# Weight pairs of an encoder layer on GpSimd's queue alone, side loads on SyncE's, sub-keys in one transfer

## The chip, the cores and the metric

The kernel runs on the 8 cores of one Trainium2 chip, each with one eighth of the 256 tokens (32 of its own) and with a copy of all weights to read. The metric is the device time in microseconds of the slowest core. The median of the kernel before is 1002.12 us over 3 runs (999.62 to 1003.45).

## What is computed

One encoder layer on x (256 tokens, 2048 columns, f32). Every matrix below is read once by every core:

```python
z = x @ w_in[l]                      # 2048 x 17920, split into a_gate_in, a_x, d_q, d_k, d_v, m_q, g
h = rg_lru_direction(xc, ..., False) + rg_lru_direction(xc, ..., True)   # xc = conv(a_x); scans over all tokens
br_a = gelu(a_gate_in) * h
br_d = diff_attention(q, k, v, lam, lam_init, diff_subln[l])
mkv = mem @ w_mem_kv[l]              # 256 memory tokens
br_m = memory_attention(m_q, mk, mv)
merged = gates[0] * (br_a @ w_branch_lru[l]) + gates[1] * (br_d @ w_branch_diff[l]) + gates[2] * (br_m @ w_branch_mem[l])
x = layer_norm(ALPHA * x + merged @ w_out[l], ln1_g[l], ln1_b[l])
# PEER: each token picks 16 experts in each of 8 heads by the best sums of two sub-key scores
s = einsum("thjc,hjnc->thjn", (x @ w_q), sub_keys)
y = sum over the 128 chosen experts of gate * gelu(x . u_table[e]) * v_table[e]
x = layer_norm(ALPHA * x + y, ln2_g[l], ln2_b[l])
```

## The kernel before

The weights are cut on the host into chunks of at most 128 partitions x 2048 f32 (1 MB) and laid one behind the other, in the order of use, in one tensor `stream`. That order, `ORDER`, is fixed by `chunk_order()`: chunk m is chunk m of every engine's program. First come 64 chunks for the memory queries, the gelu gate and the gates, mixed with the 16 chunks "ax" (a_x for all tokens; a chunk is a 128-column block); then the 16 chunks "k" with queries, memory keys, gates, the LRU branch and the memory values between them; then V, the branch products, `w_out` and, as the last 16 chunks, the PEER query weights "wq".

Two chunks that follow each other are one pair, and a pair is one transfer (2048, 1792 or 1536 KB). There are six buffers for pairs in SBUF (`raw_pair`, `PAIRS = 6`), each with its own semaphore `raw_in`. Pair q goes to buffer q mod 6, and may be loaded when PE has used both chunks of pair q - 6 (`pe_done`); function `load`, L335. An engine that issues a load waits for that first, in its own program, and everything behind it in that program waits too.

Who issues:

- SyncE (SP) issues the even pairs, on the hardware queue, and all side loads: `xoT` (the core's own tokens), `xT` (all tokens, 2 MB), eight loads of LRU gate weights `lru_w` (512 KB each, two places; L351, from the third on it waits for PE's products with the weights before, `lru_mm`), the rows of the memory tokens `rows_` (2 MB, over the LRU's tiles, waits for `summed`, L355), and the sub-keys `skT` (1 MB, over `xT`, waits for V's last chunk, L361). The sub-keys go in eight transfers, by `SK_SLICES = (15, 14, 13, 12, 11, 10, 9, 44)` partitions of 8 KB each. At the end SP stores the output (L367).
- GpSimd (POOL) issues the odd pairs on its software queue, mixed by hand with its share of the LRU: for each two ax chunks one `lru_square` (L397, waits for ScalarE's `decays`) and one `lru_select` of two instructions (L403, waits for VectorE's `scanned`). In its loop over m the load stands first, then the square (5 chunks behind the ax chunk), then the select (8 chunks behind).
- ScalarE issues two small loads at the start.

PE's program, for each chunk: wait for the pair, then either `wide` (ax and k, 16 products of 128x256, L972) or `narrow` (32 own tokens against 512 columns, L1006), then folding of narrow results (L1017) and the attention and LRU products at fixed m.

When the first half of "wq" is done, key scores (L1167) and VectorE's choice of experts give the first indices. From then on POOL gathers the experts' rows, 128 rows of 8 KB a transfer, 32 from u and 32 from v (L437), into the halves of the same six buffers. VectorE multiplies u's rows (L944), PE sums v's (L1191). A last layer norm ends the program.

## Time and profile before

| | us |
|---|---|
| median of 3 runs | 1002.12 |
| profiled execution | 1003.2 |
| span of its slowest core (first to last instruction) | 1001.3 |
| spans of the eight cores | 994.5 to 1001.3 |
| PE busy | 691.3 (69%) |
| VectorE busy | 288.3 (29%) |
| ScalarE busy | 169.8 (17%) |
| GpSimd busy | 139.7 (14%) |
| read from HBM | 328.66 MB |

The page's slices divide the span in 40 equal parts of 25 us. Their DMA line gives the mean busy share of the core's 16 DMA engines in tenths, so a share of one engine alone is 0.06. Every engine's busy time is a sum over stages with different limits; the stages are: ax and the LRU up to about 320 us, k and the memory attention to about 540, attention over all tokens, V and the branch products to about 700, w_out and wq to about 800, then the gathers.

### The profile page before, as it was taken

The page shows a single profiled execution, that of the slowest core. Times are in us where ns is not written, and L with a number is a line of the kernel's source. Part 1 is how long each engine was busy: PE and PEld are TensorE (multiplying, and loading weights), DVE is VectorE, ACT ScalarE, POOL GpSimd, SP SyncE. Part 2 cuts the span into 40 slices and gives each one's busy share as a digit, 9 for nine tenths or more (in the row PEclk, how much of TensorE's full clock was granted, in tenths as well). Part 3 has the DMA queues.
Part 4 walks back from the last instruction along what each step waited for, and adds up shares of the span by engine and source line. Part 5 has one row for each costly group of instructions (what it writes and reads, how often), then busy time and mean ns, then how long its engine had stood idle before and what let it go on. Part 6 is the DMA issues. An engine that isn't in the chain of part 4 may idle for free.

```text
span 1001.3 us, 10058 instructions; the slowest of 8 cores (994.5 to 1001.3 us)
## 1 busy us (share of the span) xinstructions
PE 691.3 (69%) x4208; PEld 399.2 (40%) x4208; DVE 288.3 (29%) x607; ACT 169.8 (17%) x321; POOL 139.7 (14%) x183
## 2 busy tenths in 40 slices
PE   1199698797999969999988986552646644333333
PEld 0066464564676747677656653110213220000000
DVE  3014243342344311202113210200003466444444
ACT  1004343144145101121000220100001120000001
POOL 1002022112121100001000000000000324232210
PEclk9699899798999979999989997775777765555555
DMA  9999999999999999999999999999999999999994
GB/s 277 334 329 332 334 337 339 334 321 337 342 337 333 314 330 341 341 339 342 335 337 335 341 341 338 340 285 336 342 344 338 337 338 330 336 338 332 335 340 169
DMA packets 29260, 329.58 MB, mean 329 GB/s; under 512 B 3327, under 2 KB 3487, under 8 KB 4767
## 3 DMA queue, kind: packets, MB, share of 16 engines
q0 software_dynamic: 18144, 192.95, 57.2%
q1 hardware_dynamic: 10879, 135.80, 40.4%
q8 instruction: 34, 0.56, 0.2%
q10 hardware_dynamic: 192, 0.19, 0.1%
q14 instruction: 11, 0.09, 0.0%
HBM read 328.66 MB, written 0.26 MB: 328 GB/s over the span
## 4 chain that ended last, share of the span: by engine, by line
DMA 55%; PE 39%; DVE 3%; issue 2%; POOL 1%; ACT 0%; SPq 0%; POOLq 0%; DVEq 0%; ACTq 0%
DMA raw<-in_stream 38%; PE ps L972 17%; DMA raw<-in_v,idx 17%; PE ps L1006 12%; PE ps L1017 3%; PE ps L1033 2%; PE ps L1191 1%; PE ps L1105 1%; PE ps L1133 1%; PE ps L1115 1%; PE ps L1079 1%; DVE raw L944 0%; PE ps L1088 0%; POOL dsq L403 0%; PE ps L1041 0%
## 5 line engine op out<-in xcount | busy, mean ns | idle before, releaser
L972 PE MATMUL ps<-xT,raw 128*128 128x256 f32 x1024 | 239.8, 394 | 46.0 <-DMA raw<-in_stream 46.0
L972 PEld LDWEIGHTS ps<-xT,raw 128*128 128x128 f32 x1024 | 200.0, 198 | 92.8 <-issue 36.8
L1191 PE MATMUL ps<-raw,smat 128*32 128x512 f32 x256 | 61.8, 1059 | 123.5 <-DMA raw<-in_v,idx 108.4
L1006 PE MATMUL ps<-raw,xoT 128*32 128x512 f32 x736 | 99.3, 615 | 14.8 <-DMA raw<-in_stream 14.8
L335 POOL DMA_DIRECT2D raw<-in_stream x62 | 34.0, 548 | 537.9 <-PE ps L1006 478.1
L454 ACT ACTIVATE quarters_<-ps 128x512 f32<-128x512 f32 (+3 forms) x71 | 39.7, 564 | 336.0 <-PE ps L1006 336.0
L944 DVE SCALAR_TENSOR_TENSOR raw<-raw,ps 128x2048 f32<-128x2048 f32 x32 | 73.1, 2286 | 79.8 <-DMA raw<-in_u,idx 75.6
L1017 PEld LDWEIGHTS ps<-fold,quarters_ 128*128 128x128 f32 (+1 forms) x528 | 67.3, 198 | 54.4 <-issue 40.1
L1191 PEld LDWEIGHTS ps<-raw,smat 128*32 128x32 f32 x256 | 6.5, 139 | 175.9 <-DMA raw<-in_v,idx 155.4
L1017 PE MATMUL ps<-fold,quarters_ 128*128 128x32 f32 (+1 forms) x528 | 73.2, 284 | 3.1 <-ACT quarters_ L454 3.1
L1006 PE MATMUL ps<-raw,merged 128*32 128x512 f32 x256 | 43.4, 826 | 31.7 <-DMA raw<-in_stream 24.9
L1006 PE MATMUL ps<-raw,qT 128*32 128x512 f32 x128 | 21.8, 815 | 36.3 <-DMA raw<-in_stream 31.5
L701 DVE COPY kT<-ps 128x256 f32<-128x256 f32 x16 | 6.8, 425 | 134.7 <-PE ps L972 134.7
L1006 PE MATMUL ps<-raw,mqT 128*32 128x512 f32 x192 | 31.1, 637 | 16.6 <-DMA raw<-in_stream 14.3
L437 POOL DMA_INDIRECT raw<-in_u,idx x32 | 30.0, 939 | 79.6 <-DVE raw L944 62.0
L403 POOL TENSOR_TENSOR dsq<-t_r,vec 128x512 f32<-128x512 f32 x16 | 26.3, 1656 | 86.3 <-DVE t_r L676 86.3
L652 DVE COPY axp<-ps 128x256 f32<-128x256 f32 x16 | 6.8, 426 | 108.7 <-PE ps L972 108.7
L437 POOL DMA_INDIRECT raw<-in_v,idx x32 | 29.9, 936 | 49.0 <-PE ps L1191 32.6
L1006 PEld LDWEIGHTS ps<-raw,xoT 128*32 128x32 f32 x736 | 18.1, 110 | 44.7 <-issue 43.8
L574 ACT ACTIVATE gl<-hdot 128x1 f32<-128x1 f32 x32 | 6.5, 203 | 160.5 <-DVE raw L944 160.5
L1006 PEld LDWEIGHTS ps<-raw,merged 128*32 128x32 f32 x256 | 9.7, 140 | 56.7 <-issue 46.1
L1033 PE MATMUL ps<-xc,lru_w 128*128 128x256 f32 x128 | 31.9, 392 | 0.0
(246 smaller groups left out, 580.6 us busy)
## 6 DMA issues: line engine op xcount, KB each, us to landing
raw<-in_stream SPq DMA_DIRECT2D x50, 2048.0 KB, 29.6
raw<-in_stream POOLq DMA_DIRECT2D x49, 2048.0 KB, 21.9
raw<-in_stream POOLq DMA_DIRECT2D x10, 1792.0 KB, 18.9
raw<-in_stream SPq DMA_DIRECT2D x8, 1792.0 KB, 25.7
raw<-in_stream SPq DMA_DIRECT2D x4, 1536.0 KB, 23.0
raw<-in_stream POOLq DMA_DIRECT2D x3, 1536.0 KB, 19.4
lru_w<-in_lru_w SPq DMA_DIRECT2D x8, 512.0 KB, 26.0
xT<-in_xT SPq DMA_DIRECT2D x1, 2048.0 KB, 33.4
```

What stands on the lines that cost most here:

```text
L335: eng.dma_start(raw_pair[q % PAIRS][:, 0:w], src).then_inc(raw_in[q % PAIRS], 16)
L403: last = pool.tensor_tensor(sel[:, b, :, :].rearrange("p d (t c) -> p d t c", c=CORES), hst[:, b, :, :].rearrange("p d (c t) -> p d t c", ...
L437: pool.indirect_dma_start(out=gathered_rows(m), out_offset=None, in_=t_in[table], in_offset=bass.IndirectOffsetOnAxis(ap=idx[:, n:n + 1], ...
L454: act.activation(quarters_[0:rows, n % 3, 0:cols], ps[bank][0:rows, 0:cols], ACT.Copy).then_inc(z_made, 1)
L944: dve.scalar_tensor_tensor(u_, u_, 1.0, xrep[:, :], ALU.mult, ALU.mult, accum_out=hdot[:, n:n + 1]).then_inc(dot_made, 1)
L972: last = pe.matmul(psW[w % 2][:, 0:TOK], weights[:, k, :], xT[:, k, :], start=k == 0, stop=k == KT - 1)
L1006: last = pe.matmul(ps[GROUPS[e][3]][OWN * k:OWN * (k + 1), 0:c.stop - c.start], stationary(fam, of, j, k), weights[:, k, c], start=first, ...
L1017: last = pe.matmul(psT[n % 2][:, b * OWN:(b + 1) * OWN], quarters_[0:rows_of(n), n % 3, b * P:(b + 1) * P], fold[0:rows_of(n), :], start=T ...
L1033: last = pe.matmul(psS[d][:, gate * TOK:(gate + 1) * TOK], lru_w[:, r % 2, ((2 * b + gate) * 2 + d) * P:((2 * b + gate) * 2 + d + 1) * P], ...
L1079: last = pe.matmul(psS[0][:, 0:MEM], qm[:, k, :], mT[:, t % 2, i * MEM:(i + 1) * MEM], start=k == 0, stop=k == KT - 1)
L1105: last = pe.matmul(psS[s % 2][:, k * P:(k + 1) * P], rows_[:, b, d0:d0 + P], pmT[:, b, :], start=b == 0, stop=b == 1)
L1191: last = pe.matmul(ps[BANK_N[0]][c * OWN:(c + 1) * OWN, :], smat[:, n % 2, :], gathered_rows(m)[:, c * WIDE:(c + 1) * WIDE], start=n == 0, ...
```

## The change

POOL issues every pair, in the order of the pairs. SP is left with the side loads. It has no loads of pairs with their waits between them any more, so each side load is issued as soon as its own wait allows; the lru_w loads from the second on also wait until the load before them has landed (`lru_in`). The sub-keys go in one transfer of 128 partitions.

```diff
-SK_SLICES = (15, 14, 13, 12, 11, 10, 9, 44)
...
                 if m in LRU_LOAD:
                     r = LRU_LOAD[m]
+                    if r >= 1:
+
+                        sp_.wait_ge(lru_in, 16 * r)
                     if r >= 2:
 
                         sp_.wait_ge(lru_mm, 2 * (r - 1))
...
                 if m == KEY_LOAD:
 
                     sp_.wait_ge(pe_done, V_END + 1)
-                    at = 0
-                    for rows in SK_SLICES:
-                        sp_.dma_start(skT[at:at + rows, :, :], t_in["skT"][at:at + rows]).then_inc(sk_in, 16)
-                        at += rows
-                if m % 4 == 1:
-                    load(sp_, m // 2)
+                    sp_.dma_start(skT[:, :, :], t_in["skT"]).then_inc(sk_in, 16)
...
         def _(pool):
-            for q in range(1, PAIRS, 2):
+            for q in range(PAIRS):
                 load(pool, q)
...
             for m in range(NCH):
-                if m % 4 == 1 and m > 1 and m // 2 + PAIRS - 1 < NCH // 2:
+                if m % 2 == 1 and m > 1 and m // 2 + PAIRS - 1 < NCH // 2:
 
                     load(pool, m // 2 + PAIRS - 1)
...
-                    pe.wait_ge(sk_in, 16 * len(SK_SLICES))
+                    pe.wait_ge(sk_in, 16)
```

SP's program from its start to the third load of LRU weights, before (`raw` is a pair's buffer, `in_stream` the weights, xN how many follow each other):

```order
1 L342 DMA xoT<-in_xoT 128x512
2 L351 DMA lru_w<-in_lru_w 128x1024
3 L335 DMA raw<-in_stream 128x4096
4 L345 DMA xT<-in_xT 128x4096
5 L335 DMA raw<-in_stream 128x4096 x2
6 L351 DMA lru_w<-in_lru_w 128x1024
7 L335 DMA raw<-in_stream 128x4096 [waits pe_done] x3
8 L351 DMA lru_w<-in_lru_w 128x1024 [waits lru_mm]
```

and SP's whole program after the change:

```order
1 L341 DMA xoT<-in_xoT 128x512
2 L353 DMA lru_w<-in_lru_w 128x1024
3 L344 DMA xT<-in_xT 128x4096
4 L353 DMA lru_w<-in_lru_w 128x1024 [waits lru_in]
5 L353 DMA lru_w<-in_lru_w 128x1024 [waits lru_mm,lru_in] x6
6 L357 DMA rows_<-in_memr 128x4096 [waits lru_summed]
7 L361 DMA skT<-in_skT 128x2048 [waits pe_done]
8 L364 DMA out_x<-yn 128x512 [waits ln_x1]
```

The pairs are gone from it, and with them every wait for `pe_done` but the sub-keys' own.

POOL's program around the first two LRU rounds, before (`dsq<-dec` is the square, the two rows `dsq<-t_r,vec` are the select):

```order
17 L335 DMA raw<-in_stream 128x4096 [waits pe_done] x3
18 L397 TENSOR_TENSOR dsq<-dec 128x1024 [waits lru_decays]
19 L335 DMA raw<-in_stream 128x4096 [waits pe_done]
20 L403 TENSOR_TENSOR dsq<-t_r,vec 128x512 [waits lru_scanned]
21 L403 TENSOR_TENSOR dsq<-t_r,vec 128x512
22 L335 DMA raw<-in_stream 128x4096 [waits pe_done]
23 L397 TENSOR_TENSOR dsq<-dec 128x1024 [waits lru_summed,lru_decays]
```

and now:

```order
17 L334 DMA raw<-in_stream 128x4096 [waits pe_done] x6
18 L394 TENSOR_TENSOR dsq<-dec 128x1024 [waits lru_decays]
19 L334 DMA raw<-in_stream 128x4096 [waits pe_done] x2
20 L400 TENSOR_TENSOR dsq<-t_r,vec 128x512 [waits lru_scanned]
21 L400 TENSOR_TENSOR dsq<-t_r,vec 128x512
22 L334 DMA raw<-in_stream 128x4096 [waits pe_done] x3
23 L394 TENSOR_TENSOR dsq<-dec 128x1024 [waits lru_summed,lru_decays]
```

The squares and selects stand where they stood; between them there are now all pairs, so each pair that is due after a square or a select is issued after it.

## Rows read from the trace of the kernel before

**Rows 1.** The page: its head, the engines, and the DMA engines' slices.

```profile
span 1001.3 us, 10058 instructions; the slowest of 8 cores (994.5 to 1001.3 us)
...
PE 691.3 (69%) x4208; PEld 399.2 (40%) x4208; DVE 288.3 (29%) x607; ACT 169.8 (17%) x321; POOL 139.7 (14%) x183
...
DMA  9999999999999999999999999999999999999994
```

**Rows 2.** The page's DMA totals and the two queues of data.

```profile
DMA packets 29260, 329.58 MB, mean 329 GB/s; under 512 B 3327, under 2 KB 3487, under 8 KB 4767
...
q0 software_dynamic: 18144, 192.95, 57.2%
q1 hardware_dynamic: 10879, 135.80, 40.4%
```

**Rows 3.** Stretches of core 7: us, busy times, PE's clock, DMA share, GB/s.

```profile
0.00:25.00 25.00, 3.74 (x20) 1.60 (x24) 8.13 (x34) 3.78 (x7) 4.55 (x34) 1.00 0.91 277
30.00:320.00 290.00, 246.75 (x1366) 165.70 (x1369) 98.02 (x182) 95.30 (x169) 49.24 (x42) 0.92 1.00 335
325.00:330.00 5.00, 5.00 (x29) 4.40 (x27) 2.37 (x5) 0.59 (x1) 2.43 (x3) 1.00 0.72 268
375.00:640.00 265.00, 237.09 (x1606) 155.53 (x1604) 47.77 (x137) 36.36 (x69) 14.47 (x25) 0.94 1.00 339
650.00:690.00 40.00, 13.94 (x76) 4.88 (x68) 1.17 (x4) 1.20 (x2) 1.05 (x2) 0.63 1.01 310
830.00:975.00 145.00, 49.52 (x212) 6.72 (x204) 63.61 (x75) 6.53 (x28) 43.08 (x46) 0.51 0.99 336
985.00:990.00 5.00, 1.94 (x8) 0.20 (x8) 2.40 (x2) 0.04 (x1) 0.00 (x0) 0.50 0.49 206
990.00:995.00 5.00, 3.86 (x16) 0.41 (x16) 0.65 (x4) 1.69 (x3) 0.00 (x0) 0.54 0.04 15
```

**Rows 4.** The page's chain that ended last, shares of the span by engine.

```profile
DMA 55%; PE 39%; DVE 3%; issue 2%; POOL 1%; ACT 0%; SPq 0%; POOLq 0%; DVEq 0%; ACTq 0%
```

**Rows 5.** Two pieces of the chain in order of time: start us, us, what.

```profile
2.60 45.17 DMA raw<-in_stream
...
143.75 37.26 DMA raw<-in_stream
```

**Rows 6.** The timeline's end: last product with gathered rows, and the output's issue.

```profile
992.84 1.92 PE L1191 MATMUL ps<-raw,smat 128*32 128x512 f32 x8 [0.52 <-DMA raw<-in_v,idx]
...
998.90 0.35 SPq L367 DMA_DIRECT2D out_x<-yn  x1
```

**Rows 7.** SP's timeline around the sub-keys: start us, us, what.

```profile
626.97 4.26 SPq L361 DMA_DIRECT2D skT<-in_skT  x8
```

**Rows 8.** DMA issues: operation, count, KB each, median us to landing.

```profile
raw<-in_stream SPq DMA_DIRECT2D x50, 2048.0 KB, 29.6
...
skT<-in_skT SPq DMA_DIRECT2D x1, 72.0 KB
```

**Rows 9.** POOL's timeline in the LRU stage; in brackets its idle time and the releaser.

```profile
91.47 3.29 POOL L403 TENSOR_TENSOR dsq<-t_r,vec 128x512 f32<-128x512 f32 x2 [4.45 <-DVE t_r L676]
...
196.86 3.29 POOL L403 TENSOR_TENSOR dsq<-t_r,vec 128x512 f32<-128x512 f32 x2 [21.02 <-DVE t_r L676]
200.10 0.59 POOL L335 DMA_DIRECT2D raw<-in_stream  x1
...
323.60 3.29 POOL L403 TENSOR_TENSOR dsq<-t_r,vec 128x512 f32<-128x512 f32 x2 [9.68 <-DVE t_r L676]
```

**Rows 10.** POOL's waits up to 330 us: total us, times, longest.

```profile
POOL raw L335 <- PE ps L1006: 106.5, 10, 35.5
POOL dsq L403 <- DVE t_r L676: 86.3, 8, 21.0
POOL dsq L397 <- ACT dec L477: 56.5, 8, 13.6
```

**Rows 11.** A wait of SP up to 340 us.

```profile
SPq L355 <- DVE hown L683: 10.3, 1, 10.3
```

## The prediction

> **What bounds the kernel now.** I looked first at the head of the page [rows 1]: all eight cores end within 7 us of each other, so one core stands for all, and the profiled one is the slowest. The page's slices and its queue table come next [rows 1, 2]. The engines' busy shares are no bound (PE 69%), but the line of the DMA engines reads 9 in 39 of 40 slices, and the two queues' packets together take 57.2 + 40.4 = 97.6% of the time of 16 engines. The core moves 329.58 MB, and that number is the kernel. The table of stretches [rows 3] gives the rate that the DMA engines hold when nothing is wrong: 339 GB/s from 375 to 640 us, where both queues carry stream rows. 329.58 MB at 339 GB/s is 972 us, of a span of 1001. The other 29 us are what can be won: the start (277 GB/s over 25 us, worth 25 x 62/339 = 4.6 us), single dips, and the end.
>
> The chain of waits [rows 4, 5] seems to say something else: 39% of it is PE. Its pieces show why this is no bound of PE: PE sits 37 us in one DMA wait, then works off in one burst what has piled up, while the DMA share stays at 0.99 to 1.00. From 30 to 320 us PE is busy 246.8 of 290 us [rows 3]; it is near, but behind. So a change that moves no bytes can win or lose only where the DMA engines are idle or slow. The stretches of [rows 3] name these places beside the start:
> - 650 to 690 us: 310 GB/s at a DMA share of 1.01. The engines are busy, but slow.
> - 325 to 330 us: 268 GB/s at a share of 0.72. Here they lack work.
> - 985 to 995 us: shares 0.49 and 0.04. A few engines, at last one alone, still work on the last gathered rows. PE's last product starts at 992.84, when they have landed, and the output is issued at 998.90 [rows 6].
>
> **The change, part by part.**
>
> *Sub-keys in one transfer.* SP issues eight transfers from 626.97 on [rows 7]; the smallest, 9 rows, has 72 KB [rows 8]. They stand in SP's queue behind its pairs, and a pair there lands 29.6 us after its issue [rows 8], so they move from about 650 us on: the slow stretch. Up to 640 us the rate is 339. A transfer of 9 to 15 rows can't be shared evenly by 16 engines in whole rows, and it writes to neighbouring partitions only; one transfer of 128 rows is like every pair. The dip costs 40 x (339 - 310)/339 = 3.4 us. Ends: nothing (another cause) and 3.4. I take 3.4, since the dip has no other new traffic in it. The place that skT waits for (V's last chunk) is the same as before, so it isn't issued notably earlier.
>
> *62 pairs go from SP's queue to POOL's.* One issue costs POOL up to 0.59 us [rows 9]. 62 x 0.59 = 37 us more on an engine that is busy 14% of the time [rows 1]: nothing, as it is hidden in POOL's waits for PE's products (106.5 us in ten waits up to 330 us [rows 10]). If that cover were gone, the worst is that 37 us come on top of the DMA engines' work only where no pair is in flight, which is rival D. The bytes are the same. What the rate does is the disputed price. With both queues it is 339 GB/s; with the software queue alone, in the gather stage, 336 (830 to 975 us), but with rows half as long. The stream lasts some 787 us (the 64 gathers of 128 rows of 8 KB, 67 MB, fill the 200 us behind it). If the second number held for all of it, this would cost 787 x 3/339 = 7.0 us. Ends: 0 and +7.0. I take 0: the row that has this stream's long rows is that of 339, and the 0.99 against 1.00 of DMA share goes with twice as many pieces for each byte.
>
> *Order of arrival.* Now pair q and pair q + 1 share the engines and land late together; the first ax chunk, which is in the third pair, waits until 47.8 us [rows 5], since in SP's queue a pair and xT (2 MB) stand ahead of it, and POOL's three pairs take their share beside them. In one queue the third pair is behind only two others, with the side loads beside them: three pairs of 2.10 MB, xT with 2.10, and 1.4 of small loads, 9.8 MB in all; 9.8/0.335 = 29 us, and the 3 us of the start make 32. PE starts its wide chunks 15 us sooner and gets pairs evenly. It wins nothing by itself: 0, because the DMA engines are full in that stretch either way. What it gives is distance between PE and the bound.
>
> *SP's waits.* Before, the rows for the memory tokens wait 10.3 us for `summed` (L355 [rows 11]), up to about 328 us, and the next pairs of SP stand behind them; that is the lack of work at 325 to 330 us, (339 - 268)/339 x 5 = 1.0 us. Those pairs no longer stand behind SP. They stand behind POOL's own wait instead, which ends at about the same moment (POOL's L403 starts at 323.60 [rows 9]). Ends 0 and 1.0; I take half, 0.5. The new wait on lru_in has nothing behind it but SP's later side loads; each is needed some 30 us later. 0.
>
> *The end.* The last gathers and the closing chain are untouched: 0 as the middle, with ends of 5.2 us less and 6.5 us more (the first two rivals).
>
> Sum: -3.4 - 0.5 = -3.9 us. The profiled execution took 1003.2 us (span 1001.3 and 1.9 around it), so 999.3 for its like; it lies 1.1 above the median shown, 1002.12, and 1002.1 - 3.9 = **998.2 us**.
>
> On the disputed term the rows leave 339 against 336 GB/s, so 998.2 against 1005.2. The Trainium skill, "DMA: Bandwidth & Descriptors", section "Issuing engines are not separate DMA queues", says that DMAs of all issuers run on the same 16 engines and that issuing from several saves sequencer time only; by it the sum is the first of the two.
>
> **The rivals.**
>
> *A. The engines end together.* In 985 to 995 us the 16 engines have on average (0.49 + 0.04) x 5 = 2.65 us of work left, but the last piece lands at 992.8. Shared evenly they would end at 987.65: 5.2 us sooner. The uneven slices load some engines more, and nothing evens that out at the end. If this is where the tail is from, even pieces take it away: 998.2 - 5.2 = 993.0. Against: a tail can as well be older than the slices.
>
> *B. The last engine falls back further.* The software queue has 192.95 MB now. Of the hardware queue's 135.80 MB only the side loads stay there, some 10 MB, so the software queue gets 319 MB. If its traffic is what holds one engine back, the 5.2 us grow by 126/193, +3.4 us: 1001.6. At worst that engine also gets the 8 rows of sub-keys of which the slices may have spared it (8 x 8 KB at 336/0.99/16 = 21.2 GB/s, 3.1 us): +6.5, 1004.7. The Trainium skill, same page, section "Latency and other measured facts", has this as its best guess for why engines 7 and 15 are usually slower: contention with the software queue's rings; by it this rival's 1001.6 is the time. Against it by the trace: in the gather stage, software queue alone, the share stays at 0.99 up to 975 us.
>
> *C. One ring gives less.* The 336 of the gather stage is the queue's rate: 998.2 + 7.0 = 1005.2. For: it is the only stretch with one queue. Against: short rows.
>
> *D. The loads stand behind the LRU on POOL. Slower.* Up to 330 us POOL waits 86.3 us for the scans (L403) and 56.5 us for the decays (L397) [rows 10], in its own order, and from now on every pair stands behind these waits, not every second. The longest: from 175.84 POOL waits 21.02 us for the scan, selects for 3.3 us, and issues the next pair at 200.10 [rows 9]: 24.3 us without a load. A pair is 2.1 MB, 6.2 us at 339. With five pairs in flight (31 us) this costs nothing; the price starts when fewer than four are in flight. With three (18.6 us) the DMA engines starve for 5.7 us; if half of the eight waits are as short as the 4.45 us at 91.47 [rows 9], the others hold 68.5 us, three of the long kind; 3 x 5.7 = 17 us, so 1015. Against: these waits are long because PE itself sat in a DMA wait of 37 us (from 143.75 on [rows 5]). With even arrival there is no such wait, and the pair behind it is then not due either. While PE runs without such a wait, POOL's is the short one.
>
> *E. It does not do what it says*: the slow stretch isn't due to the slices and stays, 1001.6 to 1002.
>
> **How the numbers follow.** Chances: forecast 0.42 (own range 995.5 to 1001), A 0.16, B 0.10, C 0.14, D 0.14, E 0.04. A measurement of this kernel tells 0.5% from no change, so faster is below 997.1 and slower above 1007.1. Faster: A and 0.12 of the forecast, 0.28. Slower: D and 0.06 of C, when it comes with B, 0.20. Same: the rest, 0.52. The range is 991 to 1008: A with 2 us more on its good side, B and C to their upper ends; it leaves out D and a little below 991.
>
> **What would show it.** Right: 650 to 690 us at 335 GB/s or more; 375 to 640 at 339; the third pair's first product near 32 us; no stretch under a DMA share of 0.95 between 50 and 330 us; the last gather landing about 4 us sooner. C shows as 336 in 375 to 640. D shows as DMA shares of 0.8 and less in 100 to 330 us and POOL loads without a wait for PE ahead of them. A and B show in the two stretches of 5 us before the last product. I am wrong altogether if the time moves by over 1% while the total of bytes and the rate of 375 to 640 us are the same.

## The result, and the profile after

The changed kernel ran in a median of 987.93 us (986.50 to 988.69, 4 runs), the kernel before beside it in 1002.79 (4 runs). The ratio is 0.9889 [0.9857, 0.9921]: on the 1002.12 us of before that is 991.0, some 11 us less. I had forecast 998.2. In some executions of either kernel the cores of one die (cores 0 to 3, or 4 to 7) end over 1% later at a lower granted clock, or the time lies over 1.5% above the kernel's fastest; such executions count in the medians shown here and below, but neither in the ratios nor in the groups of core pairs further down.

The page of the changed kernel, on core 7: its head, the engines, the slices of the DMA engines, the DMA totals, the two data queues and the chain's shares.

```profile
span 986.4 us, 10057 instructions; the slowest of 8 cores (982.0 to 986.4 us)
...
PE 731.3 (74%) x4208; PEld 415.9 (42%) x4208; DVE 288.4 (29%) x607; ACT 169.7 (17%) x321; POOL 172.3 (17%) x245
...
DMA  9999999999999999999999999999999999999994
...
DMA packets 29180, 329.57 MB, mean 334 GB/s; under 512 B 3248, under 2 KB 3408, under 8 KB 4688
...
q0 software_dynamic: 27072, 318.78, 94.7%
q1 hardware_dynamic: 1872, 9.96, 3.2%
...
DMA 50%; PE 43%; DVE 3%; ACT 1%; POOL 1%; issue 1%; POOLq 0%; DVEq 0%; ACTq 0%
```

The bytes are those of [rows 2]; what changed hands is the queue. The same bytes in a span 14.9 us shorter are a higher mean rate, 334 against 329 GB/s. PE's busy time rose by 40 us [rows 1] for the same 4208 products, at 0.90 and 0.91 of the clock in the long stretches below where it had 0.92 and 0.94 [rows 3]: the engine works slower and rests less.

The table of stretches, core 7 (us, busy times, PE's clock, DMA share, GB/s):

```profile
0.00:30.00 30.00, 5.74 (x28) 1.77 (x32) 8.12 (x34) 3.78 (x7) 6.64 (x38) 0.98 0.95 294
...
30.00:320.00 290.00, 273.38 (x1421) 178.47 (x1414) 102.65 (x189) 101.77 (x177) 64.72 (x68) 0.90 1.00 339
325.00:330.00 5.00, 5.00 (x37) 2.19 (x38) 2.38 (x7) 0.59 (x1) 1.05 (x2) 0.87 1.01 347
375.00:640.00 265.00, 236.46 (x1566) 151.77 (x1559) 48.73 (x135) 35.69 (x68) 26.06 (x47) 0.91 1.00 343
650.00:690.00 40.00, 25.95 (x137) 7.73 (x129) 1.75 (x6) 1.79 (x3) 3.18 (x6) 0.67 1.00 343
815.00:960.00 145.00, 47.25 (x196) 7.08 (x196) 60.22 (x70) 6.12 (x26) 39.43 (x43) 0.50 0.99 336
970.00:975.00 5.00, 1.63 (x12) 0.13 (x8) 2.34 (x3) 0.26 (x2) 0.00 (x0) 0.50 0.38 156
975.00:980.00 5.00, 3.74 (x16) 0.27 (x15) 0.92 (x3) 1.43 (x2) 0.00 (x0) 0.50 0.06 21
```

Read beside [rows 3]: the slow stretch at 650 to 690 us is gone (310 to 343 GB/s, worth 40 x 33/343 = 3.8 us), and so is the lack of work at 325 to 330 (1.1 us). But the two long stretches, which I had held still, rose too: 335 to 339 over 290 us (3.4 us) and 339 to 343 over 265 us (3.1 us). Those two, 6.5 us, are most of what I did not forecast; 327 to 337 GB/s from 330 to 375 us and 337 to 340 from 690 to 830 are 2.6 more. The stage of the gathers kept its 336. The end kept its shape: a stretch with half of the work, then one engine alone (0.06 is one sixteenth).

The chain of waits, core 7, its first pieces (start us, us, what):

```profile
2.53 32.71 DMA raw<-in_stream
35.37 8.83 PE ps L969 x32
50.98 7.76 PE ps L969 x32
69.87 30.94 DMA raw<-in_stream
```

POOL's waits up to 330 us (total us, times, longest):

```profile
POOL raw L334 <- PE ps L1003: 124.4, 20, 17.5
POOL raw L334 <- PE ps L969: 55.2, 10, 8.1
POOL dsq L394 <- ACT dec L474: 39.5, 8, 5.1
POOL dsq L400 <- DVE t_r L673: 36.3, 8, 5.3
```

The timeline's end, last gathered rows in PE and the output's issue:

```profile
977.34 1.94 PE L1188 MATMUL ps<-raw,smat 128*32 128x512 f32 x8 [0.54 <-DMA raw<-in_v,idx]
...
983.81 0.35 SPq L364 DMA_DIRECT2D out_x<-yn  x1
```

The third pair is used at 35.4 us instead of 47.8, and the longest DMA pieces of the chain are shorter (32.7 and 30.9 us against 45.2 and 37.3 [rows 5]). Such a piece is the time that the transfer took, and not a rest of PE. PE's own waits, and PE's work during the piece of 37.26 us, core 7 of the kernel before (total us, times, longest; us, busy times, clock, DMA share, GB/s):

```profile
PE ps L972 <- DMA raw<-in_stream: 46.0, 4, 20.7
...
143.75:181.00 37.25, 27.71 (x160) 18.14 (x160) 14.77 (x25) 18.58 (x32) 8.77 (x7) 0.93 1.00 338
```

and PE's waits in the changed kernel, both from 30 to 330 us:

```profile
PE ps L969 <- DMA raw<-in_stream: 15.8, 7, 3.5
```

So PE rested 9.5 us in that piece and not 37. POOL's waits for the LRU, 21.0 and 13.6 us at their longest before [rows 10], are now 5.3 and 5.1: with even arrival they are the short ones, as the case against rival D had it. The closing chain from the last product to the output's issue takes 6.5 us against 6.1 [rows 6].

### The profile page after: what moved, and what is told of

Its sections match the earlier page's. It is cut to its first block, busy times and chain, and to the rows that moved or that the text cites. A ratio compares the mean times of both kernels' runs of the same rounds, so it can differ in the third digit from the quotient of the medians.

```text
span 986.4 us, 10057 instructions; the slowest of 8 cores (982.0 to 986.4 us)
## 1 busy us (share of the span) xinstructions
PE 731.3 (74%) x4208; PEld 415.9 (42%) x4208; DVE 288.4 (29%) x607; ACT 169.7 (17%) x321; POOL 172.3 (17%) x245
## 4 chain that ended last, share of the span: by engine, by line
DMA 50%; PE 43%; DVE 3%; ACT 1%; POOL 1%; issue 1%; POOLq 0%; DVEq 0%; ACTq 0%
DMA raw<-in_stream 33%; PE ps L969 18%; DMA raw<-in_v,idx 17%; PE ps L1003 12%; PE ps L1014 4%; PE ps L1030 2%; PE ps L1130 2%; PE ps L1112 1%; PE ps L1188 1%; PE ps L1076 1%; PE ps L1102 1%; ACT dec L474 1%; POOL dsq L394 1%; DVE raw L941 0%; PE ps L1085 0%
## 5 line engine op out<-in xcount | busy, mean ns | idle before, releaser
L969 PE MATMUL ps<-xT,raw 128*128 128x256 f32 x1024 | 250.0, 407 | 16.0 <-DMA raw<-in_stream 16.0
L969 PEld LDWEIGHTS ps<-xT,raw 128*128 128x128 f32 x1024 | 206.3, 204 | 66.3 <-DMA raw<-in_stream 21.6
L334 POOL DMA_DIRECT2D raw<-in_stream x124 | 66.8, 540 | 555.0 <-PE ps L1003 443.8
L1003 PE MATMUL ps<-raw,xoT 128*32 128x512 f32 x736 | 106.8, 654 | 16.5 <-DMA raw<-in_stream 16.5
L1014 PEld LDWEIGHTS ps<-fold,quarters_ 128*128 128x128 f32 (+1 forms) x528 | 75.1, 219 | 62.6 <-issue 47.1
L1014 PE MATMUL ps<-fold,quarters_ 128*128 128x32 f32 (+1 forms) x528 | 81.2, 302 | 5.4 <-ACT quarters_ L451 5.4
L1003 PE MATMUL ps<-raw,merged 128*32 128x512 f32 x256 | 48.0, 887 | 25.7 <-DMA raw<-in_stream 19.1
L1003 PE MATMUL ps<-raw,mqT 128*32 128x512 f32 x192 | 34.1, 697 | 12.0 <-DMA raw<-in_stream 10.7
L1003 PE MATMUL ps<-raw,qT 128*32 128x512 f32 x128 | 26.1, 960 | 17.2 <-DMA raw<-in_stream 14.1
## 6 DMA issues: line engine op xcount, KB each, us to landing
skT<-in_skT SPq DMA_DIRECT2D x1, 1024.0 KB, 14.2
```

Of the source, the lines that this page charges most:

```text
L334: eng.dma_start(raw_pair[q % PAIRS][:, 0:w], src).then_inc(raw_in[q % PAIRS], 16)
L969: last = pe.matmul(psW[w % 2][:, 0:TOK], weights[:, k, :], xT[:, k, :], start=k == 0, stop=k == KT - 1)
L1003: last = pe.matmul(ps[GROUPS[e][3]][OWN * k:OWN * (k + 1), 0:c.stop - c.start], stationary(fam, of, j, k), weights[:, k, c], start=first, ...
L1014: last = pe.matmul(psT[n % 2][:, b * OWN:(b + 1) * OWN], quarters_[0:rows_of(n), n % 3, b * P:(b + 1) * P], fold[0:rows_of(n), :], start=T ...
```

## The experiments

The extra 6.5 us of the two long stretches had at first two explanations. **Theory Q**: one ordered queue gives a better rate than two (so the queue term, which I had bounded at zero from below, is a gain). **Theory S**: only the sub-keys pay, about 3.5 us, and the rest belongs to the executions of the kernel before in that first comparison. Twelve runs on three chips bear on them; on these chips the kernel before ran 29, 35 and 29 times beside them (medians 996.14, 1004.24 and 996.88 us). Later expectations carry other names for such theories; K, that the gain is a matter of the chip, is answered below.

### The two parts, one at a time

*The changed kernel with the eight uneven sub-key transfers again:*

```diff
-                    sp_.dma_start(skT[:, :, :], t_in["skT"]).then_inc(sk_in, 16)
+                    at = 0
+                    for rows in SK_SLICES:
+                        sp_.dma_start(skT[at:at + rows, :, :], t_in["skT"][at:at + rows]).then_inc(sk_in, 16)
+                        at += rows
...
-                    pe.wait_ge(sk_in, 16)
+                    pe.wait_ge(sk_in, 16 * len(SK_SLICES))
```

> The changed kernel with one part undone: the sub-keys in the eight uneven transfers again, everything else as changed. Theory 1 (the slices slow the DMA engines while they move): 310 GB/s instead of 342 for 40 us, so 3 to 4 us over the changed kernel, ratio to before about 0.992. Rival (the slow stretch of before was made by the two queues together with the slices, or is no matter of the slices): within 1 us of the changed kernel and 340 GB/s in 650 to 690 us. Rival 2 (the slices relieve the engine that ends last): the dip is there, but the last gathers land closer together and the time is the same as the changed kernel's.

*The kernel before with the sub-keys in one transfer, its two queues kept* (the same lines the other way round):

> The kernel before with the sub-keys in one transfer and nothing else; pairs alternate between the two queues. Theory 1: the slices' 3.4 us go, the rest of the change's gain (some 8 us, a DMA rate of 340 to 342 GB/s instead of 335 to 339 over the stream) stays away, since that belongs to the queues: about 999 us, ratio 0.9965. Rival (the whole gain comes from the sub-keys): 988 to 991 us.

*The kernel before with one sub-key transfer and all pairs on SP's hardware queue, in order, between the side loads:*

```diff
-                if m % 4 == 1:
+                if m % 2 == 1:
                     load(sp_, m // 2)
...
-            for q in range(1, PAIRS, 2):
-                load(pool, q)
...
-                if m % 4 == 1 and m > 1 and m // 2 + PAIRS - 1 < NCH // 2:
-
-                    load(pool, m // 2 + PAIRS - 1)
```

> All pairs on one queue again, but on SP's hardware queue, with the side loads between them and the sub-keys in one transfer; GpSimd issues only gathers. Theory A (one queue in order of use is what raises the rate, whichever it is): as the changed kernel, 986 to 991 us, 340 GB/s and more in 30 to 320 and 375 to 640 us. Theory B (the software queue itself moves rows faster than the hardware queue): 1000 us or more, at most 337 GB/s. Theory C (side loads beside the pairs instead of in front of them): some us above the changed kernel, with DMA shares under 0.97 around 328 us, but 342 GB/s in 375 to 640, where there are none.

*The changed kernel itself, on the same chip:*

> The changed kernel unchanged, on the same chip as the three others, as their yardstick: 0.986 to 0.992 of the kernel before. If the gain depends on the chip, the ratio is outside this.

| first chip, kernel | median us | ratio to before |
|---|---|---|
| after with uneven sub-keys | 999.12 | 1.0023 [1.0006, 1.0041] |
| before with one sub-key transfer | 992.11 | 0.9966 [0.9943, 0.9989] |
| all pairs on SP | 991.99 | 0.9954 [0.9937, 0.9972] |
| after | 994.08 | 0.9989 [0.9968, 1.0009] |

The same kernel that had won 11 us now wins 1.1, and nothing that can be told from zero. Putting the uneven transfers back costs 1.0023 - 0.9989 = 0.0034, 3.4 us; taking them out of the kernel before gives 0.0034, 3.4 us. Both ways show the term of the prediction at about its size; by their intervals each is good to some 2.5 us. The ratio 0.9966 is the number that the expectation tied to a queue gain that stays away, but the changed kernel beside it is at 0.9989, so there was no such gain. The expectation for the changed kernel, 0.986 to 0.992, was missed. Stretches of the changed kernel with uneven sub-keys, core 0, around those transfers:

```profile
620.00:660.00 40.00, 22.38 (x106) 7.53 (x102) 5.92 (x12) 3.49 (x5) 2.64 (x5) 0.63 1.01 300
660.00:700.00 40.00, 25.01 (x132) 7.56 (x124) 1.75 (x6) 1.79 (x3) 3.19 (x6) 0.67 1.00 340
```

and of the kernel before with one sub-key transfer, core 6:

```profile
30.00:320.00 290.00, 251.18 (x1388) 167.65 (x1388) 101.48 (x187) 98.72 (x174) 49.31 (x42) 0.92 1.00 338
375.00:640.00 265.00, 239.28 (x1590) 156.54 (x1593) 50.44 (x140) 35.10 (x67) 14.00 (x24) 0.93 1.00 340
650.00:690.00 40.00, 19.42 (x100) 5.91 (x96) 1.17 (x4) 1.79 (x3) 1.59 (x3) 0.63 1.00 342
```

The dip goes where the transfers go: it is back at 620 to 660, where SP, with no pairs in its program, issues them sooner, and it is gone with two queues and even pieces. A share of 1.01 at 300 GB/s is the sign to look for: the engines are busy for the whole 40 us and move (340 - 300)/340 x 40 = 4.7 us' worth less. The Trainium skill, "DMA: Bandwidth & Descriptors", section "Why a DMA increments its semaphore by 16 and not by 1", says that a transfer is spread over the largest number up to 16 that divides its row count (exceptions apart), so that 128 rows go to 16 engines and 13 or 11 rows to fewer. The dip agrees with that; no row here shows the engines one by one.

The stretches of the kernel with all pairs on SP's queue, core 7:

```profile
30.00:320.00 290.00, 276.82 (x1396) 180.09 (x1388) 101.64 (x187) 100.79 (x176) 38.26 (x23) 0.88 1.00 339
375.00:640.00 265.00, 231.70 (x1558) 148.79 (x1553) 47.86 (x132) 35.10 (x67) 1.91 (x2) 0.93 1.00 341
```

339 and 341 with the hardware queue, 339 and 343 with the software queue (after, above), 338 and 340 with both: for whole pairs the queue does not set the rate, and one ordered stream is not faster than two. The Trainium skill, same page, section "Issuing engines are not separate DMA queues", says just that of DMAs issued by different engines, and these runs bear it out.

### What the first comparison had more

The changed kernel ran again on each of two further chips, and the kernel before with one sub-key transfer on the third; the kernel before was profiled there too.

> The changed kernel unchanged again, as yardstick of this chip. The two looks so far differ: 0.9889 of before on one chip, 0.9989 on another. Theory K (the gain of the queues is a matter of the chip: where the kernel before runs at 335 GB/s in 30 to 320 us it wins 8 us, where it runs at 338 it wins nothing): the ratio follows this chip's kernel before, 0.989 if that takes 1002 us, 0.997 if it takes 996. Theory L (it is chance among executions, from the clock granted to PE): the ratio lies between, with single executions at both ends on one chip.

> The kernel before itself, for its profile on a chip where the core pairs differ. Theory N (a clock of 0.81 that holds for some 160 us comes with even arrival; the kernel before has rests of 37 us in its bursts and so none): no stretch at 0.81 between 50 and 500 us on any core. Rival (such stretches come with the chip, whatever the kernel): some pair of cores has one here too, and its span is 8 to 15 us longer than the others'.

> The changed kernel again. Undisturbed core pairs 3.3 to 3.6 us below those of the kernel before, as on the two chips before this one (992.3 to 988.7, 987.3 to 984.0); pairs with a stretch at 0.81 in 50 to 500 us 8 to 15 us above their neighbours. The time is the slowest pair's, so 0.989 if this chip grants no such stretch, 0.997 to 1.000 if it does.

> The two queues with the sub-keys in one transfer, beside the changed kernel on one chip. Theory N: undisturbed pairs as the changed kernel's within 1 us, fewer disturbed ones, so 0.996 to 0.997 of before and not above the changed kernel by more than 1 us unless this chip leaves the changed kernel's clock alone. Rival (one queue is worth 1% by itself, as the first comparison of the traces says, 335 to 340 GB/s): 8 us above the changed kernel in undisturbed pairs too.

| chip, kernel | median us | ratio to before |
|---|---|---|
| second, after | 1002.45 | 0.9986 [0.9960, 1.0012] |
| third, after | 992.16 | 0.9963 [0.9941, 0.9985] |
| third, before with one sub-key transfer | 991.96 | 0.9961 [0.9940, 0.9982] |

Four comparisons of one change gave 0.9889, 0.9989, 0.9986 and 0.9963. Theory K falls with the second chip: the kernel before took 1004.24 us there, which by K should have given 0.989. The kernel before on the third chip, core 7:

```profile
30.00:320.00 290.00, 249.25 (x1375) 166.75 (x1375) 99.55 (x183) 96.82 (x171) 49.25 (x42) 0.92 1.00 337
375.00:640.00 265.00, 239.12 (x1595) 155.32 (x1597) 50.40 (x139) 35.70 (x68) 14.46 (x25) 0.93 1.00 342
650.00:690.00 40.00, 12.70 (x80) 3.96 (x80) 1.17 (x4) 1.20 (x2) 1.05 (x2) 0.66 1.01 317
```

This is the same code as in [rows 3] on the same core number, and its span there was 989.3 us against 1001.3. Its rates are 337 and 342 GB/s where [rows 3] have 335 and 339. The dip at 650 is in both. So 335 and 339 were no property of two queues: of the four GB/s that the change seemed to gain in each long stretch, the kernel before has two and three without it. Theory Q falls, theory S stands for its first half. Its second half is not shown. Why the kernel before ran 12 us longer in that first comparison stays open; the clock of its cores was no lower there (0.816 against 0.815 on core 7). And the changed kernel was faster there too: its four executions, 986.50 to 988.69 us, all lie below the fastest of its 38 on the three chips of these runs (989.13). So something of the place or the time of that comparison parted the two kernels, and no run here shows what.

The spans by core say the same more sharply. Cores 0 and 1, 2 and 3, 4 and 5, 6 and 7 mostly end within some us of each other. On the second chip these pairs of cores fall in two groups, at about 985 and 1000 us; on the other two they are one group with a tail, and the split is only a mark. I took the longer core of each pair, split at 994.5 us, and give the median of the lower group ("undisturbed" pairs from here on) and the share of the upper one:

| | before | after | before, one sub-key transfer | after, uneven sub-keys | all on SP |
|---|---|---|---|---|---|
| first chip, lower | 992.3 | 988.8 | 988.4 | 992.9 | 988.3 |
| first chip, share above | 0.10 | 0.11 | 0.04 | 0.35 | 0.00 |
| second chip, lower | 987.8 | 984.4 | | | |
| second chip, share above | 0.46 | 0.48 | | | |
| third chip, lower | 992.2 | 988.2 | 987.7 | | |
| third chip, share above | 0.14 | 0.05 | 0.02 | | |

(The 0.35 is partly the split itself: that kernel's lower group reaches up to it.) In the lower group the change gives 3.5, 3.4 and 4.0 us on three chips, close to my 3.9; the sub-keys alone give 3.9 and 4.5, and undoing them costs 4.1. The queue term is then +0.4 and +0.5 us, which is not to be told from zero. What the time of the slowest core shows beyond that is how often a pair falls into the upper group, and there the changed kernel was not better than two queues with one sub-key transfer: 5 of 44 pairs against 2 of 48, and 2 of 44 against 1 of 48, too few to call it worse.

### Why a pair of cores is slow in the changed kernel

One reason shows in the profiles. The changed kernel on the first chip, cores 4 and 6 of one execution:

```profile
core 4 of [0, 1, 2, 3, 4, 5, 6, 7], span 998.7 us
...
80.00:240.00 160.00, 159.43 (x768) 101.60 (x767) 56.48 (x102) 58.31 (x104) 38.73 (x39) 0.82 1.00 339
280.00:320.00 40.00, 40.00 (x191) 27.75 (x190) 14.34 (x29) 17.30 (x28) 6.61 (x8) 0.81 1.00 340
320.00:375.00 55.00, 55.00 (x283) 37.18 (x280) 10.98 (x31) 5.34 (x9) 7.77 (x12) 0.81 0.99 329
375.00:500.00 125.00, 123.73 (x701) 83.80 (x701) 19.78 (x60) 16.79 (x29) 12.30 (x21) 0.89 0.92 306
...
core 6 of [0, 1, 2, 3, 4, 5, 6, 7], span 985.5 us
...
80.00:240.00 160.00, 143.35 (x774) 94.90 (x772) 57.92 (x104) 59.39 (x105) 38.75 (x39) 0.95 1.00 338
...
320.00:375.00 55.00, 49.43 (x287) 34.54 (x288) 9.98 (x32) 4.75 (x8) 4.77 (x9) 0.94 0.99 343
375.00:500.00 125.00, 121.94 (x766) 84.51 (x760) 20.85 (x63) 17.40 (x30) 12.88 (x22) 1.00 1.00 341
```

From 80 to 240 us both have nearly the same number of products and the same rate (339 and 338 GB/s), but core 4 is granted 0.82 and needs 159 of the 160 us, core 6 0.95 and 143. Nothing is lost yet. Core 4's PE has no slack left, falls behind the stream, and from 375 to 500 us the DMA engines wait for free buffers: share 0.92, 306 GB/s, (341 - 306)/341 x 125 = 12.8 us, and core 4 ends 13.2 us after core 6. PE has become the bound there. 0.81 is neither of the clock's two usual levels (1.2 GHz would read 0.50, 2.4 GHz 1.00), and it comes on both cores of a pair: cores 2 to 5 in this execution ended at 993.3 to 998.7 us, the other four at 985.5 to 988.8.

The Trainium skill, "TensorE: Matmul & The Clock Gate", section "Seeing it yourself", tells of a third level: a peak-current limit holds a whole die at 13/16 of the clock, 0.81, while several of its cores run dense products. The level agrees with the rows; that the whole die has it does not hold in this execution, since cores 4 and 6 are on one die.

The sign taken is a stretch of 80 us and more with a granted clock of 0.80 to 0.83. None of the four profiles with whole pairs in two queues (before twice, before with one sub-key transfer twice) has one. Of those with one ordered stream or with halves, eight taken on the three chips have it on two to eight cores. Two have none by this sign, the first comparison's and the half-wide kernel's below, but the level itself is in both. In the changed kernel of the first comparison it comes in short pieces; core 0:

```profile
76.00:90.00 14.00, 14.00 (x68) 9.39 (x68) 6.22 (x11) 3.34 (x6) 4.35 (x4) 0.81 0.99 337
92.00:100.00 8.00, 6.04 (x44) 2.98 (x40) 1.84 (x5) 3.71 (x9) 0.64 (x3) 1.00 1.00 331
```

It always comes by pairs of cores, and sometimes on all four of a die. Its price differs (longer core of each pair, us):

| profile | pairs with it | pairs without |
|---|---|---|
| after, first chip | 996.0, 998.7 | 987.9, 988.8 |
| after, second chip | 983.6, 991.2, 990.9 | 980.1 |
| after, third chip | 988.8, 989.8, 992.4 | 988.3 |
| all on SP, first chip | 984.5, 987.1 | 986.2, 986.0 |
| after with uneven sub-keys, first chip | 992.8, 1000.4 | 994.5, 991.9 |
| halves, one queue, second chip | 1001.1 | 987.8, 987.5, 987.1 |
| halves, two queues, second chip | 1007.4, 1004.7; only from 530 us on: 995.7, 996.0 | |

So pairs with it end from nothing to 14 us later than those without, less on the third chip (0.5 to 4.1 us) than the 8 to 15 that I had expected there. My reading is that it costs nothing while PE catches up before the stream has to wait. With two queues PE works in bursts with rests of some 10 us between them: in the kernel with one sub-key transfer, core 6, 130 to 190 us,

```profile
130.00:160.00 30.00, 30.00 (x173) 20.20 (x171) 12.27 (x22) 13.97 (x27) 6.30 (x5) 1.00 1.00 340
160.00:190.00 30.00, 19.10 (x106) 11.84 (x104) 7.60 (x16) 8.54 (x15) 3.03 (x3) 0.83 1.00 340
```

and in the changed kernel, core 4 of the execution above,

```profile
130.00:160.00 30.00, 30.00 (x140) 19.57 (x142) 10.16 (x17) 11.87 (x21) 7.42 (x8) 0.81 0.99 334
160.00:190.00 30.00, 30.00 (x149) 18.83 (x142) 11.97 (x22) 11.88 (x21) 7.76 (x8) 0.81 1.00 341
```

From 130 to 160 us the first does 173 products at the full clock and then has 11 us of rest; the second never rests and does 140. That made **theory P**: an even stream leaves PE no long rest, and the clock is held down for it. Two kernels tried it, and two more asked what the split in transfers does.

*Two pairs at a time: the changed kernel, whose PE also waits for the next pair before every second one.*

```diff
                     pe.wait_ge(*arrived(m))
+                    if m % 4 == 0:
+                        pe.wait_ge(*arrived(m + 2))
```

> The changed kernel, but PE begins an even pair only when the next pair has landed too, so it works in bursts of two pairs with longer rests, as in the kernel before; transfers and queues as changed. Theory M (even arrival leaves PE without rests, the granted clock then sits at 0.81 for 100 us and more on some cores, PE becomes the bound in 320 to 500 us and the core loses up to 10 us): fewer cores at a mean clock under 0.78, and no execution of 997 to 1000 us; median 1 to 3 us under the changed kernel where that has such executions, the same where it has none. Rival (the clock falls independently of how PE's work is spread): the same share of cores with low clock, and a time the same or longer by the later PE.

It took a median of 1008.1 us beside 1004.24 for before. Eleven of its twelve executions took over 1005 us and one 989.77, so no ratio can be given. Of all its pairs, 32 of 48 were above 994.5 us, against 27 of 52 of the changed kernel's beside it: the edit did not help. All eight cores of its profile have the long stretch at 0.81, and cores 0 to 3 end at 1000 to 1004 us. But it is no clean test of theory P. Cores 0 and 4 of its profile:

```profile
65.00:190.00 125.00, 125.00 (x603) 78.69 (x605) 47.79 (x86) 44.26 (x78) 27.57 (x29) 0.81 0.99 341
...
100.00:110.00 10.00, 3.61 (x15) 2.35 (x8) 2.43 (x3) 7.47 (x13) 2.43 (x2) 0.75 0.97 335
160.00:180.00 20.00, 13.90 (x70) 9.69 (x68) 3.43 (x6) 8.53 (x15) 2.96 (x3) 0.83 1.00 342
190.00:320.00 130.00, 130.00 (x612) 85.65 (x610) 45.38 (x83) 45.95 (x82) 28.80 (x30) 0.81 0.93 320
```

On core 0, as on five others, the level is there from about 60 us or sooner, and from then on PE has no rest at all: the rests that the edit was to give never came. Cores 4 and 5 did have two, of some 6 us each, and fell to 0.81 after the second. So rests of 6 us did not keep the clock up there, in one profile; the rests of some 10 us of two queues were not tried in this stream.

*Half of the wide products, to give PE room.* This kernel leaves out the second half of the input columns in the ax and k chunks:

```diff
-                for k in range(KT):
-                    last = pe.matmul(psW[w % 2][:, 0:TOK], weights[:, k, :], xT[:, k, :], start=k == 0, stop=k == KT - 1)
+                for k in range(KT // 2):
+                    last = pe.matmul(psW[w % 2][:, 0:TOK], weights[:, k, :], xT[:, k, :], start=k == 0, stop=k == KT // 2 - 1)
```

> The changed kernel with only the first 8 of the 16 products of each ax and k chunk, so PE's load in 30 to 540 us falls by some 110 us (half of the input columns are left out of a_x and of the keys); every transfer stays. Theory P (a clock of 0.81 costs time only where PE has no slack, in the wide stage): all pairs within 3 us of each other, none above 994, 2 to 10 us below the changed kernel where that has disturbed pairs. Rival (disturbed pairs are slow by their memory, and the clock is a sign of it): the same share of slow pairs as the changed kernel.

Its ratio was 0.9981 [0.9956, 1.0006], its lower group 989.2 us with 0.06 above, beside 988.2 and 0.05 for the changed kernel. PE is busy 228.7 of the 290 us to 320 on core 7, the rate 339 as ever: with less work in this stage PE gives nothing back, so on an undisturbed core PE isn't the bound. I had expected 2 to 10 us less than the changed kernel where that has disturbed pairs; it took 994.68 us beside 992.16. The sign, 80 us and more at 0.80 to 0.83, is on no core of its profile, where six cores of the changed kernel's have it on the same chip. That is no evidence for a link from PE's load to the clock, though. Cores 7 and 3:

```profile
220.00:370.00 150.00, 129.82 (x609) 75.31 (x610) 46.77 (x99) 43.18 (x73) 27.75 (x32) 0.73 1.00 339
...
220.00:370.00 150.00, 114.98 (x614) 68.16 (x613) 47.25 (x100) 43.27 (x73) 28.22 (x33) 0.85 1.00 342
```

On cores 4 to 7, the whole die, no stretch of 10 us from 220 to 370 us reads over 0.81, while cores 0 to 3 reach 1.00: the level is there, broken by short falls to 0.50 where PE rests, and these pull the mean below 0.80. So the level came with half of the wide products too, on four cores in place of six. What is left of theory P is that it came in no profile of whole pairs in two queues; why, is not shown. On the upper group this run says little, because the changed kernel had few such pairs there.

*Each pair in halves, one chunk a transfer: chunk 0 on SP's queue and chunk 1 on POOL's; or both on POOL's.* Both use rows of 8 KB instead of 16.

```diff
-        def load(eng, q):
+        def load(eng, q, halves=(0, 1)):
...
-            eng.dma_start(raw_pair[q % PAIRS][:, 0:w], src).then_inc(raw_in[q % PAIRS], 16)
+            cut = chunk_width(2 * q)
+            for h in halves:
+                part = slice(cut, w) if h else slice(0, cut)
+                eng.dma_start(raw_pair[q % PAIRS][:, part], src[:, part]).then_inc((raw_in, raw_in1)[h][q % PAIRS], 16)
```

> Each pair is cut into its two chunks: SP's hardware queue carries the first, GpSimd's software queue the second, so both queues work on the same pair. Order of arrival is that of one queue, the number of queues that of before. Theory A (order of arrival and PE's early start matter, not the number of rings): as e5_halves_one_queue. Theory A2 (two rings at once are what costs rate): 3 to 8 us above e5, 335 to 338 GB/s.

> The changed kernel with each pair in two transfers of one chunk, both on the software queue; a chunk's row is 8 KB then instead of a pair's 16 KB. It is the control of e4. If short rows cost rate, as the 336 against 339 GB/s of the gather stage allow: up to 7 us above the changed kernel. If not: the same.

| second chip, kernel | median us | ratio to before | lower group | share above |
|---|---|---|---|---|
| after (one queue, whole pairs) | 1002.45 | 0.9986 [0.9960, 1.0012] | 984.4 | 0.48 |
| halves, one queue | 995.10 | 0.9928 [0.9888, 0.9968] | 988.4 | 0.17 |
| halves, two queues | 1000.97 | 0.9967 [0.9934, 1.0000] | 992.0 | 0.45 |

On undisturbed pairs the halves cost 4.0 us, and issuing them from two engines 3.6 more: the first new sign that shorter rows or more transfers, and two rings, cost something, but not in the form that I had bounded. Rows and number of transfers changed together here, so which of them costs is not shown. Yet by the time of the slowest core halves in one queue won 7 us over the changed kernel on this chip, because fewer pairs were in the upper group (0.17 against 0.48). I have no mechanism for that. The upper group's cause is not settled either: a long stretch at 0.81 is one way into it, shown above on one core; what brings it about on some pairs of one execution and not on others is open. So is how the pairs of the kernel before get there (0.46 of them on this chip). No profile of it has such a stretch, but none was taken on this chip, and there the mean clock of its upper pairs is lower, 0.798 against 0.817 in the lower group; for the changed kernel it is 0.792 in both.

## Why the prediction was right and wrong

**Sub-keys, -3.4 us: right.** Read from a dip at a DMA share of 1.01, priced by rate, and found at 3.4 us by undoing it and at 3.4 and 3.9 us by doing it alone, each good to some 2.5 us; by undisturbed pairs it is 4.1, 3.9 and 4.5. The reason, rows that don't share evenly among the engines, agrees with this and was not tested by itself. One reading was off: the sub-keys were issued at 612.8 us in place of 627.0, sooner than I had said, at no effect that shows. Rival E falls.

**Queue rate, 0 (ends 0 and +7.0): the value held, the lower end did not hold what was measured first.** On the two chips where it could be compared the queue costs about half a microsecond or nothing, hardware or software alike, and rival C's 336 in 375 to 640 us stood in no undisturbed core of the changed kernel. In the first comparison, though, the rates of the two long stretches rose by 6.5 us, and my ends, 0 and +7.0, left no room for a gain. This is the step that failed: that 339 GB/s is the rate when nothing is wrong was read from one execution's row. The same code ran 342 in that stretch on another chip. The size of a term like 3/339 has to be compared with how one kernel's rate differs from execution to execution, and a single profile doesn't show that. My last sentence of warning, that I am wrong altogether if the time moves by over 1% while the rate of 375 to 640 us stays, did not come up: the time moved by 1.1% and the rate moved with it.

**The stretch at 325 to 330, -0.5: not to be settled.** It was 347 GB/s in the first profile, but 240 at a share of 0.73 on core 7 of the changed kernel on the third chip, and 368 on core 3 of the kernel before there. It is of the size of what changes from one execution to the next.

**Order of arrival, 0: right in kind, with a side that I missed.** The third pair's first product stood at 35.4 us on the way from 47.8 to the 32 that I had worked out, and it won nothing by itself, as said. That PE "gets pairs evenly" I took for pure distance from the bound. On some pairs of cores it was the opposite: a granted clock of 0.82 from 80 to 240 us and 0.81 from 280 to 375 us, PE busy throughout, and 12.8 us lost later. None of my rivals was that PE becomes the bound. The reading behind this term was off as well: I took the chain's piece of 37 us for a wait of PE, but PE was busy for 27.7 us of it, and its longest wait up to 330 us was the first, 20.7 us.

**SP's waits, 0: right.** The side loads have their queue for themselves: sub-keys land 14.2 us after their issue, and nothing waits.

**The end, 0: right.** After, the last stretches are 0.38 and 0.06, before 0.49 and 0.04 [rows 3]. With even pieces the tail is as long (rival A falls: the slices don't cause it), and with 319 MB instead of 193 on the software queue it is no longer (rival B falls).

**Rival D, slower, 0.14:** the counter-argument decided. The waits that were to starve the stream went from 21.0 to 5.3 us. They were long with the late pair: 21.0 us of waiting began at 175.84, and that pair landed at 181.0. That PE sat in a wait of 37 us, as I argued, was not so.

In sum the direction was right, the mechanism that carried it was right, and the size of the first comparison, 11 us for 3.9, was outside my forecast's own range and at the edge of the whole one. That it still lay inside is luck: the lower edge, 991, came from rival A, whose mechanism did not happen. Of those 11 us the experiments tie 3.4 to 3.9 to the sub-keys. The others were not met again on three chips.

## What to carry to other kernels

A stretch in which the DMA engines showed a full share but a lower rate came here from the shape of what was in flight, so look for transfers with few or uneven rows there; a stretch with a low share lacks work, and needs an earlier issue. For whole pairs the engine that issues a transfer hardly mattered. A DMA piece of the chain is the transfer's time; how long the engine behind it rests is read from its waits. And a mean clock over a stretch hides its levels: read it in short stretches before you say that a level is absent. Where a change is worth well under 1%, compare it on more than one chip and by pairs of cores before you believe the rows of one profile; and prefer here the smallest change, one sub-key transfer in the kernel before, which gave 0.9966 and 0.9961 on two chips, no worse than the changed kernel beside it.

## What the hardware showed that I had not expected

- TensorE's granted clock can sit at 0.81 to 0.82 for 160 us (80 to 240 us of core 4 above), on both cores of a pair at once, while other cores of the same die are at 0.94 to 1.00 (cores 4 and 6 above). In the half-wide kernel a whole die was held at 0.81 and below from 220 to 370 us (cores 4 to 7).
- Cores come in pairs: on the second chip the longer cores of the pairs lay around 984 and around 1000 us for one kernel, about half of them in each group.
- The kernel before had a span of 1001.3 us on core 7 in one execution and 989.3 on another chip, with a mean clock of 0.816 and 0.815, and about 1% less rate in nearly every stretch.
- Each pair in two transfers with rows of 8 KB, in place of one with rows of 16, cost 4.0 us on undisturbed pairs (988.4 against 984.4), at equal bytes.
